# Where an RMSNorm's factor is applied: ahead of the transposes, or behind the projections

## The chip, the cores and the metric
One NeuronCore of a Trainium2 chip runs the whole program. The metric is device microseconds of one execution; lower is better.

## The reference
A decoder trunk of two layers on 256 tokens of width 1024, float32. What matters here is the first norm of a layer and its projections:

```python
h = rms_norm(x, ln1_g[l])            # x * rsqrt(mean(x*x) + EPS) * gain
proj = h @ w_in[l]
qa, ka, va, qf, kf, vf, fz, gz = jnp.split(proj, split_points, axis=-1)
...
log_f = jax.nn.log_sigmoid(fz + b_forget[l])
gates = jax.nn.sigmoid(gz)
...
x = x + (g_a * ya + g_f * yf) @ w_o[l]
x = x + hierarchical_moe(rms_norm(x, ln2_g[l]), ...)
```

qa, ka, qf and kf are normalised per head and go into a differential and a forgetting attention; fz are eight forget logits per token, gz 2048 gates. The mixture of experts has 32 experts, two for each token. The norm's factor is one number per token, so it can be taken out of the product: proj[t] = factor[t] * ((x[t] * gain) @ w_in).

## The kernel before
Five engines run programs of their own, ordered by semaphores. In each layer:

**Into the layer.** Tokens lie on partitions, in two tiles t of 128. DVE forms mean(x*x)+EPS for each tile (`square_mean`, L816), POOL raises it to -1/2 (`power`, L541), DVE multiplies the rows by that factor into `hn` (`normed`, L823). PE transposes `hn`, 16 blocks of 128x128, two to a half bank (`transposes`, L1337); after every four blocks it signals one of four PSUM banks. ACT writes the high part of h with the gain as scale (L618), DVE the low part, that is the rest (L843): a product of two fp32 numbers is made from three fp32r products, high x high, high x low, low x high (`group3`, L1327 to L1329).

**Projections.** SP loads 14 weight chunks of 2 MB a layer in an order written out by hand (`front`): six of 512 columns for q, k and v, four of 512 gate columns, two output matrices, two halves of w_o. The first chunk of layer 0 comes in two halves. Each chunk is split in halves or quarters: ACT copies the high part (`split_hi`, L607), DVE subtracts for the low part (`split_lo`, L828). `project(j)` multiplies both token tiles by chunk j; ACT copies the result out of PSUM (L648), then splits chunk j+2. DVE squares q and k per head (L884), splits chunk j+2 and normalises and rotates the heads. After `project(1)` come the forget logits (eight rows on partitions 0 to 7, tokens in the free dimension), which DVE (`forget_bent`, L862 to L867) and ACT bend into log sigmoids; `project(3)` waits for them before its second tile.

**Attention.** Nineteen steps s. In the first sixteen, PE makes a score pair and one 128x256 block of gates, channels on partitions; ACT applies tanh straight from PSUM (L673), and PE reuses that bank two steps later. DVE masks and reduces the scores, scales the probabilities, copies the attention results out, and splits the remaining weights. Then come the output products, w_o, the residual and the router.

**Experts.** Sixteen pairs of experts; SP streams 6 chunks of 2 MB a pair into whatever buffer has become free. Each expert has room for 64 tokens. Code for more tokens stands behind a branch at the layer's end (`If(most > CAP)`), on PE with the first expert unrolled ahead of a loop over the others. After the last pair ACT (L744) and DVE (L1272) copy the residual rows back from PSUM.

```python
for t in range(TT):
    square_mean(NORM1, t)
for t in range(TT):
    normed(NORM1, t)
split_lo(0, 0, 2)
```

Of the kernel before, what the change touches and what calls it, by code (L numbers as in the profile page):

```python
# [37 lines left out]
P = 128  # L38
D = 1024
T = 256  # L40
# [99 lines left out]
def hybrid_trunk(nc, x, positions, ln1_g, w_in, b_forget, q_norm_diff_g, k_norm_diff_g, lam_q1, lam_k1, lam_q2,  # L140
                 lam_k2, subln_g, q_norm_fox_g, k_norm_fox_g, w_diff_out, w_fox_out, w_o, ln2_g, w_router_group,
                 b_router_group, w_router_expert, b_router_expert, w_exp_gate, w_exp_up, w_exp_down, out):
    with ExitStack() as ctx:
# [80 lines left out]
        qk_gain = sb("qk_gain", [P, 4, L, HD])  # L224

        lam_v = hT[:, 0:2, :].rearrange("p c t -> p (c t)").rearrange("p (i l d) -> p i l d", i=4, l=L)
        lam_p = hT[:, 2, :].rearrange("p (i l d) -> p i l d", i=2, l=L)
# [62 lines left out]
        meansq_ready, rstd_ready = sem("meansq_ready"), sem("rstd_ready")  # L290
        hn_ready, hT_psum, hT_act, hT_dve = sem("hn_ready"), sem("hT_psum"), sem("hT_act"), sem("hT_dve")
        h_hi_ready, h_lo_ready = sem("h_hi_ready"), sem("h_lo_ready")
# [278 lines left out]
        def _(act):  # L571
# [19 lines left out]
            act.wait_ge(gains_psum, 1)  # L591
            act.activation(gains[:, :], ps[:, 0, 0:2 * L * KD + L], ACT.Copy).then_inc(gains_sb, 1)

            for l in range(L):
                def split_hi(n, q, quarters):

                    if (l, n) == (0, 0):
                        act.wait_ge(*((w_first, 16) if q == 0 else front_full(l, n)))
# [12 lines left out]
                split_hi(0, 0, 2)  # L611
                if l:
                    split_hi(0, 2, 2)

                for b in range(4):
# [4 lines left out]
                    last.then_inc(h_hi_ready, 1)  # L620
                if l == 0:
                    split_hi(0, 2, 2)
                split_hi(1, 0, 2)
# [14 lines left out]
                for j in range(6):  # L638
                    for t in range(TT):
                        act.wait_ge(tok_psum, l * 12 + 2 * j + t + 1)  # L640
                        src = ps[:, token_bank(j, t), :]
                        if j < 2:
                            dst = qk_diff[:, j, t, :]
                        elif j < 4:
                            dst, src = qk_fox[:, j - 2, t, :, 0:HD], src.rearrange("p (m d) -> p m d", m=8)
                        else:
                            dst = val[:, t, 512 * (j - 4):512 * (j - 3)]
                        act.activation(dst, src, ACT.Copy).then_inc(tok_sb, 1)  # L648
                    if j < 5:
# [14 lines left out]
                for s in range(MAPS + 3):  # L664
                    if s < MAPS:
# [5 lines left out]
                                       accum_out=row_sum[:, s, 1:2]).then_inc(exp_done, 1)  # L671
                        act.wait_ge(gz_psum, l * 16 + s + 1)
                        act.activation(gT[:, s, :], ps[:, s % 2, 0:T], ACT.Tanh, scale=0.5).then_inc(gz_sb, 1)  # L673
                    if s == MAPS:
# [81 lines left out]
        def _(dve):  # L756
# [56 lines left out]
            for l in range(L):  # L813
# [5 lines left out]

                def normed(k, t):  # L820

                    dve.wait_ge(rstd_ready, l * len(STATS) + (k + t + 1))
                    dve.tensor_scalar(hn[:, t, :], xr[:, t, :], rstd[:, k + t, 0:1], None, ALU.mult).then_inc(hn_ready, 1)  # L823

                def split_lo(n, q, quarters):

                    dve.wait_ge(w_hi, l * SPLITS + (QUARTERS * n + (4 if (n, q) == (0, 2) else q + quarters)))
                    dve.tensor_tensor(part_of(ring_split, SLOT_OF[n], q, quarters), part_of(ring, SLOT_OF[n], q, quarters),  # L828
                                      part_of(ring_split, HI_SLOT[n], q, quarters).bitcast(F32),
                                      ALU.subtract).then_inc(w_lo, quarters)  # L830

                for t in range(TT):
                    if l == 0:
                        dve.wait_ge(x_loaded[t], 16)
                    square_mean(NORM1, t)
                for t in range(TT):
                    normed(NORM1, t)
                split_lo(0, 0, 2)

                for b in range(4):  # L840
                    dve.wait_ge(h_hi_ready, l * 4 + b + 1)
                    for c in (2 * b, 2 * b + 1):
# [110 lines left out]
                for s in range(MAPS + 3):  # L953
# [13 lines left out]
                    if u is not None:  # L967
# [308 lines left out]
                with dve.If(most > CAP):  # L1276
# [13 lines left out]
                    with dve.Fori(0, E) as e:  # L1290
# [4 lines left out]
                        for g in range(4):  # L1295
# [11 lines left out]
        def _(pe):  # L1307
# [10 lines left out]
            rows_n = 2 * L * KD + L  # L1318
            nc.tensor.transpose(ps[:, 0, 0:rows_n], stage[:, :], ident[0:rows_n, 0:rows_n]).then_inc(gains_psum, 1)
            pe.wait_ge(gains_sb, 1)  # L1320

# [10 lines left out]
            for l in range(L):  # L1332
                def transposes():
                    pe.wait_ge(hn_ready, l * 2 + 2)
                    for c in range(KD):
                        for t in range(TT):
                            last = nc.tensor.transpose(ps[:, c // 2, (c % 2) * T + t * P:(c % 2) * T + (t + 1) * P],  # L1337
                                                       hn[:, t, P * c:P * (c + 1)], ident[:, :])
                        if c % 2:
# [34 lines left out]

                project(1)
                pe.wait_ge(fz_w_lo, l + 1)
                group3(ps[0:FOX, 7, 0:T], [((w_fz_hi[:, c, :], w_fz_lo[:, c, :]), (h_hi[:, c, :], h_lo[:, c, :]))
# [53 lines left out]
                for s in range(MAPS + 3):  # L1431
                    if s < MAPS:
# [23 lines left out]
                    if s == MAPS:  # L1456
                        pe.wait_ge(subln_ready, l + 1)
                        pe.wait_ge(gz_sb, l * 16 + 16)
                        head_transposes(0)
# [228 lines left out]
                with pe.If(most > CAP):  # L1688
                    def over(e, first):
                        n = before * (4 * E) + 4 * e  # L1690
                        if first:
                            pe.wait_ge(x_back_dve, l * TT + TT)
                            pe.wait_ge(x_back_act, l * TT + TT)
                            pe.wait_ge(ov_rows, before * TT + TT)
                            for c in range(KD):
                                for t in range(TT):
                                    last = nc.tensor.transpose(ps[:, c // 2, T * (c % 2) + P * t:T * (c % 2) + P * (t + 1)],
                                                               over_rows[:, t, P * c:P * (c + 1)], ident[:, :])
                            last.then_inc(ov_hT_psum, 1)
                            pe.wait_ge(ov_hT_sb, before + 1)  # L1700
                        pe.wait_ge(ov_loaded, before * (48 * E) + 48 * e + 48)
                        for f in range(KF):
                            for i in range(2):
# [3 lines left out]
                            last.then_inc(ov_gu, 1)  # L1707
                        pe.wait_ge(ov_hid, n + 4)
                        if not first:
                            pe.wait_ge(ov_added, n)  # L1710
                        for g in range(4):
# [35 lines left out]
```

## Time and profile before

| | |
|---|---|
| median of 3 runs (lowest, highest) | 1347.88 us (1347.80, 1349.76) |
| the profiled execution, its own time | 1348.07 us |
| its span, first to last instruction | 1346.3 us |
| PE busy, share of the span | 1281.0 us, 95% (7793 matmuls, 7793 weight loads) |
| DVE busy | 492.5 us, 37% |
| ACT busy | 313.0 us, 23% |
| POOL busy | 74.1 us, 6% |
| DMA, mean | 346 GB/s; 428 GB/s in most slices of the expert stages |
| instruction queue q8 | 66 blocks, 1.08 MB |

Layer 0's mixing runs from 0 to about 220 us, its experts to 674, layer 1's mixing to about 890, its experts to 1340. The span and the device's own time differ by 1.77 us, which lies outside the first and last instruction. A busy share is a mean over stages with different limits; PE is counted busy during pipelined matmuls even where it isn't at full rate.

### The profile page before, as it was taken

The numbers are of one execution on the slowest core, as the hardware profiler recorded it, in microseconds if no ns is written. First come the engines' busy times: TensorE is split into PE (matmuls) and PEld (weight loads), VectorE is DVE, ScalarE is ACT, GpSimd is POOL, SyncE is SP. The second block draws the span as 40 slices with busy tenths as digits, with TensorE's granted clock in tenths as the row PEclk, the third lists the DMA queues.
The fourth block names the chain that finished last, engine by engine and source line by source line (L and its number), as shares of the span: only waits on it lengthen the run. The fifth ranks groups of instructions, "written<-read, shape, count | busy, mean of one in ns | idle before, by whom it ended". The sixth has DMA issues, their size and how long they took to land.

```text
span 1346.3 us, 18059 instructions
## 1 busy us (share of the span) xinstructions
PE 1281.0 (95%) x7793; PEld 751.6 (56%) x7793; DVE 492.5 (37%) x982; ACT 313.0 (23%) x506; POOL 74.1 (6%) x59
## 2 busy tenths in 40 slices
PE   6999999999999999999989999989999999998997
PEld 5889996444444444344368899954444444444432
DVE  6967674121112111121189676742111211111111
ACT  5556542101001100000155555321100010000001
POOL 1410003000000000000024000120000000000000
PEclk9999998999999999999989999989999999999999
DMA  8543549999999999999935335699999999999995
GB/s 247 200 175 126 188 180 402 428 427 427 428 426 427 427 427 427 428 428 425 410 129 188 125 126 188 254 416 427 427 428 427 428 427 426 427 427 427 428 423 233
DMA packets 67017, 465.67 MB, mean 346 GB/s; under 512 B 11090, under 2 KB 12148, under 8 KB 39284
## 3 DMA queue, kind: packets, MB, share of 16 engines
q1 hardware_dynamic: 66000, 464.15, 83.8%
q8 instruction: 66, 1.08, 0.3%
q10 hardware_dynamic: 932, 0.28, 0.1%
q14 instruction: 19, 0.16, 0.0%
HBM read 463.37 MB, written 1.05 MB: 345 GB/s over the span
## 4 chain that ended last, share of the span: by engine, by line
PE 77%; DMA 19%; DVE 2%; issue 1%; ACT 0%; DVEq 0%; POOL 0%; SPq 0%; ACTq 0%
PE ps L1578 35%; DMA ring<-in_w_exp_gate_dram 8%; PE ps L1313 8%; PE ps L1327 8%; DMA ring<-in_w_exp_up_dram 8%; PE ps L1329 8%; PE ps L1328 8%; PE ps L1675 3%; DMA vq<-in_w_exp_gate_dram 2%; PE ps L1648 2%; PE ps L1635 1%; DMA ring<-in_w_in_dram 1%; PE ps L1471 1%; PE ps L1408 1%; PE ps L1553 0%
## 5 line engine op out<-in xcount | busy, mean ns | idle before, releaser
L1578 PE MATMUL ps<-ring,qkd 128*64 128x512 f32 x1216 | 346.6, 602 | 15.3 <-DMA ring<-in_w_exp_gate_dram 7.2
L1578 PEld LDWEIGHTS ps<-ring,qkd 128*64 128x64 f32 x1216 | 110.2, 138 | 161.0 <-issue 160.7
L1327 PE MATMUL ps<-ring_split 128*128 128x256 f32 (+1 forms) x448 | 153.6, 343 | 3.1 <-DVE ring_split L843 2.7
L1578 PE MATMUL ps<-ring,qkT 128*64 128x512 f32 x512 | 155.8, 595 | 0.0
L1329 PE MATMUL ps<-ring_split 128*128 128x256 f32 (+1 forms) x448 | 148.1, 331 | 0.0
L1328 PE MATMUL ps<-ring_split 128*128 128x256 f32 (+1 forms) x448 | 148.0, 330 | 0.0
L828 DVE TENSOR_TENSOR ring_split<-ring,ring_split 128x2048 fp32r<-128x2048 f32 (+1 forms) x62 | 127.7, 2083 | 7.1 <-ACT ring_split L607 7.1
L1201 DVE SCALAR_TENSOR_TENSOR qkT_split<-ps,slot_gate,qkd_split 128x512 fp32r<-128x512 f32 x64 | 48.1, 751 | 207.9 <-ACT qkd_split L735 207.9
L1167 DVE TENSOR_TENSOR pick<-slot_no,place 128x128 bf16<-128x128 f32 x64 | 15.8, 288 | 253.1 <-PE ps L1313 253.0
L607 ACT ACTIVATE ring_split<-ring 128x2048 fp32r<-128x2048 f32 (+1 forms) x60 | 106.1, 1794 | 6.1 <-DMA ring<-in_w_in_dram 6.1
L1183 DVE SCALAR_TENSOR_TENSOR qkT<-ps,slot_rstd,qkT 128x512 f32<-128x512 f32 x32 | 36.2, 1130 | 193.5 <-PE ps L1578 193.5
L730 ACT ACTIVATE qkT<-ps,slot_rstd 128x512 f32<-128x512 f32 x32 | 22.0, 687 | 322.7 <-DVE pT_split L1195 322.7
L735 ACT ACTIVATE qkd_split<-ps,slot_gate 128x512 fp32r<-128x512 f32 x64 | 44.0, 687 | 227.2 <-PE ps L1578 198.4
L1313 PE MATMUL ps<-pick,x_hi_mid 128*128 128x128 bf16 x1024 | 94.8, 222 | 1.3 <-DVE pick L1167 1.3
L1327 PEld LDWEIGHTS ps<-ring_split 128*128 128x128 f32 x448 | 85.6, 191 | 17.2 <-issue 4.8
L1313 PEld LDWEIGHTS ps<-pick,x_hi_mid 128*128 128x128 bf16 x1024 | 80.1, 99 | 26.1 <-issue 25.8
L1578 PE MATMUL ps<-qkT,qkd 128*64 128x512 f32 x224 | 88.5, 611 | 5.3 <-DMA ring<-in_w_exp_gate_dram 4.4
L1313 PE MATMUL ps<-pick,x_lo 128*128 128x128 bf16 x512 | 90.9, 222 | 0.0
L1328 PEld LDWEIGHTS ps<-ring_split 128*128 128x128 f32 x448 | 85.7, 191 | 7.9
L1329 PEld LDWEIGHTS ps<-ring_split 128*128 128x128 f32 x448 | 85.5, 191 | 7.8
L1578 PE MATMUL ps<-gT,qkd 128*64 128x512 f32 x192 | 84.6, 594 | 4.5 <-DMA xr_hT<-in_w_exp_gate_dram 3.6
L1578 PE MATMUL ps<-vq,qkd 128*64 128x512 f32 x224 | 86.5, 601 | 1.5 <-DMA ring<-in_w_exp_gate_dram 1.5
(261 smaller groups left out, 1803.3 us busy)
## 6 DMA issues: line engine op xcount, KB each, us to landing
ring<-in_w_exp_down_dram SPq DMA_DIRECT2D x40, 2048.0 KB, 30.9
ring<-in_w_exp_gate_dram SPq DMA_DIRECT2D x38, 2048.0 KB, 25.9
ring<-in_w_exp_up_dram SPq DMA_DIRECT2D x38, 2048.0 KB, 32.7
ring<-in_w_in_dram SPq DMA_DIRECT2D x19, 2048.0 KB, 8.9
qkT<-in_w_exp_gate_dram SPq DMA_DIRECT2D x8, 2048.0 KB, 27.2
vq<-in_w_exp_up_dram SPq DMA_DIRECT2D x8, 2048.0 KB, 24.4
gT<-in_w_exp_up_dram SPq DMA_DIRECT2D x6, 2048.0 KB, 22.2
xr_hT<-in_w_exp_up_dram SPq DMA_DIRECT2D x6, 2048.0 KB, 27.3
```

Of the source, the lines that this page charges most:

```text
L607: act.activation(part_of(ring_split, HI_SLOT[n], q, quarters), part_of(ring, SLOT_OF[n], q, quarters), ACT.Copy).then_inc(w_hi, quarters)
L735: act.activation(down_hi[h], ps[:, work_bank(r, 1 - h), :], ACT.Copy, scale=slot_gate[:, :]).then_inc(down_hi_ready, 1)
L828: dve.tensor_tensor(part_of(ring_split, SLOT_OF[n], q, quarters), part_of(ring, SLOT_OF[n], q, quarters), part_of(ring_split, HI_SLOT[n], ...
L1183: dve.scalar_tensor_tensor(out=hid.rearrange("p (c q) -> p c q", c=KF), in0=ps[:, work_bank(r, 1), :].rearrange("p (q c) -> p c q", c=KF), ...
L1201: dve.scalar_tensor_tensor(out=down_lo[h], in0=ps[:, work_bank(r, 1 - h), :], scalar=slot_gate[:, :], in1=down_hi[h].bitcast(F32), op0=ALU ...
L1313: last = mm(out_ap, a, b, start=(i == 0), stop=(i == len(pairs) - 1))
L1327: mm(out_ap, a_hi, b_hi, start=(i == 0), stop=False)
L1328: mm(out_ap, a_hi, b_lo, start=False, stop=False)
L1329: last = mm(out_ap, a_lo, b_hi, start=False, stop=(i == len(parts) - 1))
L1578: last = mm(ps[half, bank, :], a[:, half], b[e], start=(i == 0), stop=(i == len(parts) - 1))
L1648: done = mm(ps[half, work_bank(r, 1 - h), :], hidT[:, f, half], w[:, e, c, 512 * h:512 * (h + 1)], start=(f == 0), stop=(f == KF - 1))
L1675: last = mm(ps[:, SUM_BANK + 2 * t + h, :], spread[:, P * t:P * (t + 1)], part[h], start=False, stop=stop and part is down_lo)
```

## The change
The residual rows are transposed as they are, and the high and low parts hold x times gain. The factor is applied later, at three places: ACT's copy of q, k and v takes it as its scale (tokens on partitions there); DVE multiplies each gate block by a row of factors into SBUF ahead of the tanh, and the forget logits too. The row of factors, alike on all partitions, is made by PE: ones times a diagonal matrix of factors, which DVE forms from the identity. PE frees a gate bank when DVE has multiplied, not when ACT has done the tanh. In layer 1 the mean square follows the split of chunk 1. The first chunk's splits are in quarters; in layer 0 they come behind h's parts, in layer 1 they alternate with them. The transposed gains go to another bank. In the overflow code on PE, one loop over all 32 experts replaces the unrolled first expert and the loop over 31.

```diff
 # ACT
-                split_hi(0, 0, 2)
                 if l:
-                    split_hi(0, 2, 2)
+                    split_hi(0, 0, 1)
+                    split_hi(0, 1, 1)
+                else:
+                    act.wait_ge(gains_sb, 1)
...
-                if l == 0:
-                    split_hi(0, 2, 2)
+                for q in range(2 if l else 0, QUARTERS):
+                    split_hi(0, q, 1)
...
-                        act.activation(dst, src, ACT.Copy).then_inc(tok_sb, 1)
+                        if j == 0:
+                            act.wait_ge(rstd_ready, l * len(STATS) + NORM1 + t + 1)
+                        act.activation(dst, src, ACT.Copy, scale=rstd[:, NORM1 + t, 0:1]).then_inc(tok_sb, 1)
...
-                        act.wait_ge(gz_psum, l * 16 + s + 1)
-                        act.activation(gT[:, s, :], ps[:, s % 2, 0:T], ACT.Tanh, scale=0.5).then_inc(gz_sb, 1)
+                        act.wait_ge(gz_scaled, l * 16 + s + 1)
+                        act.activation(gT[:, s, :], gT[:, s, :], ACT.Tanh, scale=0.5).then_inc(gz_sb, 1)
 # DVE
-                for t in range(TT):
-                    if l == 0:
+                if l == 0:
+                    dve.sem_inc(ov_added, 4)
+                    for t in range(TT):
                         dve.wait_ge(x_loaded[t], 16)
-                    square_mean(NORM1, t)
-                for t in range(TT):
-                    normed(NORM1, t)
-                split_lo(0, 0, 2)
+                        square_mean(NORM1, t)
 
                 for b in range(4):
+                    if l:
+                        split_lo(0, b, 1)
                     dve.wait_ge(h_hi_ready, l * 4 + b + 1)
...
-                split_lo(0, 2, 1)
-                split_lo(0, 3, 1)
+                if l == 0:
+                    for q in range(QUARTERS):
+                        split_lo(0, q, 1)
                 split_lo(1, 0, 2)
                 split_lo(1, 2, 2)
+                if l:
+                    for t in range(TT):
+                        square_mean(NORM1, t)
...
+                for t in range(TT):
+                    dve.wait_ge(rstd_ready, l * len(STATS) + NORM1 + t + 1)
+                    last = dve.tensor_scalar(rstd_diag[:, t, :], ident[:, :], rstd[:, NORM1 + t, 0:1], None, ALU.mult)
+                last.then_inc(diag_ready, 1)
...
                 def forget_bent():
+                    dve.wait_ge(rb_psum, l + 1)
+                    dve.tensor_copy(rstd_row, ps[:, 6, 0:T])
+                    done()
                     dve.wait_ge(fz_psum, l + 1)
-                    dve.tensor_scalar(fz_z[:, :], ps[0:FOX, 7, 0:T], bf[:, bass.ds(l, 1)], None, ALU.add)
+                    dve.tensor_tensor(fz_z[:, :], ps[0:FOX, 7, 0:T], rstd_row[0:FOX, :], ALU.mult)
+                    done()
+                    dve.tensor_scalar(fz_z[:, :], fz_z[:, :], bf[:, bass.ds(l, 1)], None, ALU.add)
...
+                    if s < MAPS:
+                        dve.wait_ge(gz_psum, l * 16 + s + 1)
+                        dve.tensor_tensor(gT[:, s, :], ps[:, s % 2, 0:T], rstd_row, ALU.mult).then_inc(gz_scaled, 1)
                     u = last_unit(s - 3)
...
-                done()
+                dve.drain().then_inc(x_whole, 1)
 # PE
-            pe.wait_ge(gains_sb, 1)
...
-                    pe.wait_ge(hn_ready, l * 2 + 2)
+                    if l:
+                        pe.wait_ge(x_whole, l)
+                    else:
+                        for t in range(TT):
+                            pe.wait_ge(x_loaded[t], 16)
...
-                                                       hn[:, t, P * c:P * (c + 1)], ident[:, :])
+                                                       xr[:, t, P * c:P * (c + 1)], ident[:, :])
...
                 project(1)
+                pe.wait_ge(diag_ready, l + 1)
+                for t in range(TT):
+                    last = group(ps[:, 6, P * t:P * (t + 1)], [(ones_r[:, :].bitcast(F32), rstd_diag[:, t, :])])
+                last.then_inc(rb_psum, 1)
...
-                            pe.wait_ge(gz_sb, l * 16 + s - 1)
+                            pe.wait_ge(gz_scaled, l * 16 + s - 1)
...
-                    over(0, True)
-                    with pe.Fori(1, E) as e:
-                        over(e, False)
+                    with pe.Fori(0, E) as e:
...
```

## Rows read from the trace of the kernel before
**Rows 1.** The page: the chain that ended last, by engine
```profile
PE 77%; DMA 19%; DVE 2%; issue 1%; ACT 0%; DVEq 0%; POOL 0%; SPq 0%; ACTq 0%
```
**Rows 2.** The chain in order of time (start us, us, what): one weight wait
```profile
585.62 40.62 DMA ring<-in_w_exp_up_dram
```
**Rows 3.** Who PE waited for, 683 to 880 us
```profile
PE ps L1327 <- DVE qkd_split L946: 1.8, 1, 1.8
PE ps L1327 <- DVE ring_split L828: 0.5, 1, 0.5
```
**Rows 4.** Timeline of the start (start us, us, engine, line, operation)
```profile
7.83 0.18 ACT L592 ACTIVATE gains<-ps 128x34 f32<-128x34 f32 x1
...
10.04 1.91 ACT L607 ACTIVATE ring_split<-ring 128x2048 fp32r<-128x2048 f32 x1 [2.03 <-DMA ring<-in_w_in_dram]
...
15.19 0.79 PE L1327 MATMUL ps<-ring_split 128*128 128x512 f32 x1 [2.68 <-DVE ring_split L843]
...
20.70 3.72 ACT L607 ACTIVATE ring_split<-ring 128x2048 fp32r<-128x2048 f32 x2 [3.61 <-DMA ring<-in_w_in_dram]
```
**Rows 5.** The chain in order of time, start: two of its matmuls
```profile
17.27 0.43 PE ps L1328
...
22.38 0.23 PE ps L1328
```
**Rows 6.** Timeline of the boundary between the layers
```profile
673.57 1.29 DVE L1272 COPY xr_hT<-ps 128x512 f32<-128x512 f32 x2 [0.80 <-issue]
...
674.06 0.60 ACT L744 ACTIVATE xr_hT<-ps 128x512 f32<-128x512 f32 x1 [0.83 <-PE ps L1675]
674.58 3.71 ACT L607 ACTIVATE ring_split<-ring 128x2048 fp32r<-128x2048 f32 x2
675.39 1.23 DVE L816 CUSTOM_DVE_ANT_0 hn<-xr_hT 128x1024 f32<-128x1024 f32 x1 [0.53 <-issue]
...
676.70 2.29 POOL L541 TENSOR_TENSOR rstd<-meansq,minus_half 128x1 f32<-128x1 f32 x2 [454.71 <-DVE meansq L816]
...
678.21 1.58 DVE L823 TENSOR_SCALAR hn<-xr_hT,rstd 128x1024 f32<-128x1024 f32 x2 [0.43 <-POOL rstd L541]
...
679.84 3.45 PE L1337 MATMUL ps<-ident,hn 128*128 128x128 f32 x16 [5.82 <-DVE hn L823]
680.99 3.27 ACT L618 ACTIVATE ring_split<-ps,gains 128x256 fp32r<-128x256 f32 x8 [2.70 <-PE ps L1337]
681.90 3.33 DVE L843 SCALAR_TENSOR_TENSOR ring_split<-ps,gains,ring_split 128x256 fp32r<-128x256 f32 x8
...
686.50 0.47 PE L1327 MATMUL ps<-ring_split 128*128 128x512 f32 x1 [0.47 <-DVE ring_split L828]
```
**Rows 7.** Groups of instructions by form, 0 to 900 us, and one score pair
```profile
L735 ACT ACTIVATE qkd_split<-ps,slot_gate 128x512 fp32r<-128x512 f32 x32 | 22.0, 687 | 114.5 <-PE ps L1578 99.3 <-PE ps L1648 15.2
...
L828 DVE TENSOR_TENSOR ring_split<-ring,ring_split 128x1024 fp32r<-128x1024 f32 x12 | 14.4, 1217 | 0.0
...
L992 DVE COPY hn<-ps 128x256 f32<-128x256 f32 x8 | 3.4, 425 | 9.6 <-PE ps L1313 9.6
...
96.37 0.92 PE L1313 MATMUL ps<-qkT 64*128 64x128 f32 x4
```
**Rows 8.** Timeline of layer 0's projections
```profile
61.28 4.52 DVE L828 TENSOR_TENSOR ring_split<-ring,ring_split 128x2048 fp32r<-128x2048 f32 x2
...
64.56 0.50 PE L1327 MATMUL ps<-ring_split 128*128 128x512 f32 x1
```
**Rows 9.** Busy time in layer 0's attention (us, engines with instructions, clock, DMA)
```profile
93.00:161.00 68.00, 68.00 (x529) 63.98 (x527) 49.15 (x103) 40.92 (x102) 1.64 (x1) 1.00 0.39 144
```
**Rows 10.** DMA queues (packets, MB, share), 676 to 677 us
```profile
q8 instruction: 1, 0.02, 7.7%
```
**Rows 11.** PE at the boundary (us, PE busy, granted clock, DMA)
```profile
679.00:682.00 3.00, 2.16 (x10) 0.50 0.31 115
...
683.00:684.00 1.00, 1.00 (x7) 1.00 0.00 0
```

More of the change, by code:

```diff
@@ L224, in hybrid_trunk @@
         qk_gain = sb("qk_gain", [P, 4, L, HD])
+        rstd_row = hT[:, 3, :]
+        rstd_diag = pT[:, :, :].rearrange("p a b -> p (a b)")[:, 4 * TT * 8 * HALF:4 * TT * 8 * HALF + TT * P].rearrange(
+            "p (t s) -> p t s", t=TT)
         lam_v = hT[:, 0:2, :].rearrange("p c t -> p (c t)").rearrange("p (i l d) -> p i l d", i=4, l=L)
@@ L290, in hybrid_trunk @@
         meansq_ready, rstd_ready = sem("meansq_ready"), sem("rstd_ready")
-        hn_ready, hT_psum, hT_act, hT_dve = sem("hn_ready"), sem("hT_psum"), sem("hT_act"), sem("hT_dve")
+        x_whole, diag_ready, rb_psum, gz_scaled = sem("x_whole"), sem("diag_ready"), sem("rb_psum"), sem("gz_scaled")
+        hT_psum, hT_act, hT_dve = sem("hT_psum"), sem("hT_act"), sem("hT_dve")
         h_hi_ready, h_lo_ready = sem("h_hi_ready"), sem("h_lo_ready")
@@ L591, in _ @@
             act.wait_ge(gains_psum, 1)
-            act.activation(gains[:, :], ps[:, 0, 0:2 * L * KD + L], ACT.Copy).then_inc(gains_sb, 1)
+            act.activation(gains[:, :], ps[:, 7, 0:2 * L * KD + L], ACT.Copy).then_inc(gains_sb, 1)
             for l in range(L):
@@ L597, in split_hi @@
                     if (l, n) == (0, 0):
-                        act.wait_ge(*((w_first, 16) if q == 0 else front_full(l, n)))
+                        act.wait_ge(*((w_first, 16) if q < 2 else front_full(l, n)))
                     elif q == 0:
@@ L818, in square_mean @@
                                              accum_out=meansq[:, k + t, 0:1]).then_inc(meansq_ready, 1)
-                def normed(k, t):
-                    dve.wait_ge(rstd_ready, l * len(STATS) + (k + t + 1))
-                    dve.tensor_scalar(hn[:, t, :], xr[:, t, :], rstd[:, k + t, 0:1], None, ALU.mult).then_inc(hn_ready, 1)
                 def split_lo(n, q, quarters):
-                    dve.wait_ge(w_hi, l * SPLITS + (QUARTERS * n + (4 if (n, q) == (0, 2) else q + quarters)))
+                    dve.wait_ge(w_hi, l * SPLITS + (QUARTERS * n + q + quarters))
                     dve.tensor_tensor(part_of(ring_split, SLOT_OF[n], q, quarters), part_of(ring, SLOT_OF[n], q, quarters),
@@ L1318, in _ @@
             rows_n = 2 * L * KD + L
-            nc.tensor.transpose(ps[:, 0, 0:rows_n], stage[:, :], ident[0:rows_n, 0:rows_n]).then_inc(gains_psum, 1)
-            pe.wait_ge(gains_sb, 1)
+            nc.tensor.transpose(ps[:, 7, 0:rows_n], stage[:, :], ident[0:rows_n, 0:rows_n]).then_inc(gains_psum, 1)
             def group3(out_ap, parts, before=None):
@@ L1375, in _ @@
                 project(1)
+                pe.wait_ge(diag_ready, l + 1)
+                for t in range(TT):
+                    last = group(ps[:, 6, P * t:P * (t + 1)], [(ones_r[:, :].bitcast(F32), rstd_diag[:, t, :])])
+                last.then_inc(rb_psum, 1)
+                pe.wait_ge(gains_sb, 1)
                 pe.wait_ge(fz_w_lo, l + 1)
@@ L1457, in _ @@
                         pe.wait_ge(subln_ready, l + 1)
-                        pe.wait_ge(gz_sb, l * 16 + 16)
+                        pe.wait_ge(gz_scaled, l * 16 + 16)
                         head_transposes(0)
@@ L1688, in _ @@
                 with pe.If(most > CAP):
[L1689 to L1700, printed above, removed]
+                    pe.wait_ge(x_back_dve, l * TT + TT)
+                    pe.wait_ge(x_back_act, l * TT + TT)
+                    pe.wait_ge(ov_rows, before * TT + TT)
+                    for c in range(KD):
+                        for t in range(TT):
+                            last = nc.tensor.transpose(ps[:, c // 2, T * (c % 2) + P * t:T * (c % 2) + P * (t + 1)],
+                                                       over_rows[:, t, P * c:P * (c + 1)], ident[:, :])
+                    last.then_inc(ov_hT_psum, 1)
+                    with pe.Fori(0, E) as e:
+                        n = before * (4 * E) + 4 * e + 4
                         pe.wait_ge(ov_loaded, before * (48 * E) + 48 * e + 48)
+                        pe.wait_ge(ov_hT_sb, before + 1)
                         for f in range(KF):
@@ L1707, in over @@
                             last.then_inc(ov_gu, 1)
-                        pe.wait_ge(ov_hid, n + 4)
-                        if not first:
-                            pe.wait_ge(ov_added, n)
+                        pe.wait_ge(ov_hid, n)
+                        pe.wait_ge(ov_added, n)
                         for g in range(4):
```

## The prediction, made before the change was run

> **What bounds the kernel now.** I read the page's chain first, then the chain in order of time, PE's waits, the two places where PE starts a layer, and the stretches in between. The chain that ended last is 77% PE and 19% DMA [rows 1]. The DMA share lies in the experts: a weight wait there is up to 40.62 us long [rows 2], so the second half of an expert stage runs at the pace of its weights. Those weights are requested as the mixing stage frees buffers. A layer therefore ends later or earlier by as much as its mixing stage does, and what counts is PE's time in mixing. There PE hardly waits: from 683 to 880 us twice, 2.3 us together [rows 3]. What is left to win is the way into a layer, where PE waits for the norm.
>
> At the start PE's first projection begins at 15.19 [rows 4]. The first half weight chunk is split from 10.04 on, high part (ACT, 1.91 us) and then low part (DVE), before h's low parts. From 15.19 until 20.6 the matmuls stand 0.43 us apart, later 0.23 [rows 5]: half rate, which the recorded clock of that stretch doesn't show. At the layer boundary the last copy of the residual starts at 673.57; mean square, power, scaling, transposes, ACT's high and DVE's low parts follow, and the last four chunks of the first projection start at 686.50 [rows 6].
>
> **Boundary of layer 1: the gain.** Removed: the power (2.29 us) and the two scalings (1.58) ahead of the transposes. The mean square now follows the splits of chunk 1. PE's signal is the drain after which DVE started its mean square, so about 675.4. Sixteen transposes take 3.45 us, the first bank is done at 676.3. ACT splits two quarters from 674.58; a half chunk takes 1.91 us [rows 4], so 676.5. Its eight high parts take 3.27 us, so banks end at 677.3, 678.2, 679.0, 679.8, and the last two quarters at 680.9 and 681.85. DVE alternates a quarter (1.15 us from start to start, 1.22 alone [rows 7]) with a bank of low parts (3.33/4 = 0.83): 676.8, 678.2, 679.35, 680.2; then it waits for ACT's third quarter, 680.9; 682.05, 682.9, 684.05, 684.9. PE's last two chunks (six matmuls of 0.228) then end at 686.3. Before, twelve from 686.50 ended at 689.25. Gain 2.9 us.
>
> The mean square is now issued at about 689.3 and ends at 691.7, and two powers on POOL take 2.3 us, so the factors are there at 691.9 and 693.0. ACT's first token copy would be ready at 686.4 and waits 5.5 us for them; behind it in ACT's queue stand the second copy and the split of chunk 2, which starts at 693.7 instead of 695.5. The second projection occupies PE until 702.7, so nobody is late. DVE's wait for the power, with the diagonals, holds only the first square sums, which need the copies anyway. POOL has nothing else then. No DMA is added or moved, so SP's queue keeps its order.
>
> **Added on PE**, once a layer: two 128-column fp32 matmuls to spread the factors. The nearest row is a score pair: 384 columns in 0.92 us [rows 7]; 256 of them, 0.5 (0.3 to 0.6). In layer 1 it is on the path.
>
> **Layer 0: a gain that DVE takes back.** PE transposes before the weights arrive. ACT does the eight high parts first, after its copy of the gains (8.0 to 11.2), a quarter to 12.2, DVE its low part to 13.4: PE starts 1.8 us earlier. If the matmul rate rises as much later as it did, that is the gain; between 0.9 and 2.6 with an earlier or later rise. But the second chunk arrives at 20.70 [rows 4] in either kernel, and DVE splits it, makes the constants and starts the query norms after that. Its chain gets longer: 0.2 for scaled copies (0.69 us for a scaled 128x512 eviction, 0.60 for a plain one [rows 6, 7]), and in the forget branch a 128x256 copy out of PSUM (0.425 [rows 7]) with its drain and one more addition (about 0.35 with drain): 0.85. So DVE's split of chunk 4, started at 61.28, starts at 62.3 and its first half (2.26 us of 4.52) is done at 64.6. PE begins that projection at 64.56 [rows 8]. PE arrives earlier and waits: layer 0 changes by +0.1 us (between -1.0, if nothing of DVE's addition shows, and +0.5 if a drain costs twice that). The spread matmuls are hidden there behind this wait. The diagonals (two 128x128 products on DVE, under one 128x256 copy each) lie where DVE waits for the token copies: 0, and if that cover goes, 0.4.
>
> **Attention: nothing, by this count.** Sixteen times a layer DVE multiplies a gate block from PSUM, priced at 0.425 by the copy of that shape [rows 7] (bounds 0.3 to 0.55), and ACT's tanh reads SBUF instead; ACT, busy for 40.92 of 68 us there, has room for it and for the scaled copies [rows 9]. DVE is busy for 49.15 of 68 us; 6.8 more make 55.95, 82%. In DVE's order the multiply waits for PE's gate block, and the attention copy and a weight split stand behind it; PE reuses the bank two steps later, and scores too have a step of slack. I estimate from these durations that the tightest split keeps some 2 us. Cost 0, bound +2 per layer. If the cover goes, 13.6 us in two layers is at stake (below).
>
> **Overflow code.** The trace has no instruction of it, so it only has to be jumped over. At 676 to 677 us a block of instructions lands on instruction queue q8 (PE's, by its 1.08 MB on the page), while weights still arrive [rows 10]. PE is idle there anyway; in the new kernel it would start 1.2 us earlier than that. If the target must still be fetched, transposes start at 676.6 and the sequence above ends at 687.25, a gain of 2.0 instead of 2.9. The Trainium skill (Runtime: NRT & Kernel Launch, section Instruction fetch mechanics) says that a taken branch out of the fetched window waits for a fetch; by that rule the sum is 0.9 us worse wherever the halved jump still leaves the window, and the block in that row fits it without proving it. I take 0: half the code is jumped.
>
> **Clock at the boundary.** Between 679 and 682 us the granted clock is 0.50 after PE's rest, and 1.00 from 683 on [rows 11], so the transposes paid for the rise. In the new kernel the transposes come at once, but the first eight chunks come in bursts with 0.6 to 1.1 us between them. Bounds: 0, and 2.7, half of the 5.4 us at half rate of the start. I take 0, the nearer row. The skill's rule (TensorE: Matmul & The Clock Gate, section HAM oscillation) speaks against the change: waits between bursts can bring the clock down again; by it the sum would lose up to all of the gain.
>
> **Sum.** Layer 0 +0.1, boundary -2.9, spread +0.5, rest 0: -2.3. The profiled execution took 1348.07 (span 1346.3 and 1.77 around it), 0.19 above the median 1347.88; off that median, 1345.6 us.
>
> **Rivals.**
> A, the forecast: 0.45, itself 1344.8 to 1346.6.
> B, more is kept: half of the 1.0 us that DVE had to spare in layer 0, and 1.0 of the 1.3 us that DVE idles in my boundary sequence. For it: every duration of DVE is rounded up. Against it: DVE is the later engine in both. 1344.1; 0.25.
> C, the boundary's gain goes into the jump and the clock: 0.9 from the fetch, or 1 to 2 from the clock, 1346.5 to 1347.6. For it: both stand in rows 10 and 11; against it: half the code, shorter rests. 0.20. That the shorter code does nothing belongs here.
> D, slower: in attention DVE's queue becomes the bound. Place: the gate multiply ahead of the attention copy and split. It decides once DVE is over some 2 us late, for example if a multiply with its wait takes 0.8 instead of 0.425. Half of 13.6 us on PE: 1352.4. For it, DVE's queue is in order and gets sixteen waits; against it, 82% busy. 0.10.
>
> A measurement of this kernel tells 0.2%, 2.7 us, from no change: faster is below 1345.2. B and 0.13 of A: 0.38 faster. The rest of A and C: 0.52 same. D: 0.10 slower. The range leaves out D and the outer ends of B: 1343.6 to 1348.0.
>
> **What would show it.** Transposes at about 675.5, the first projection ending near 691.8 instead of 695.0, DVE's low split of chunk 4 as PE's releaser at about 64.6 in layer 0, no new PE wait between 93 and 161, the clock at 1.00 from 683 on. It is wrong if PE waits for the gate multiply, if layer 0's experts start over 0.5 us earlier or later, or if transposes start after 676.

## The result, and the profile after

The changed kernel took 1340.72 us (median of four runs, 1338.61 to 1342.53), the kernel before 1348.82 in the same comparison: ratio 0.9939, 95% interval [0.9923, 0.9955], 8.1 us less. Faster, the way the sum pointed (the forecast itself gave 0.38 to a measurable gain and 0.52 to none), but three and a half times its 2.3 us. Two later comparisons of the same program, below, gave 0.9964 [0.9952, 0.9977] and 0.9967 [0.9954, 0.9979], so 4.5 to 4.9 us. Of the 5.8 us by which the first comparison went beyond the sum, some 3.4 didn't come back and 2.4 did; both parts have to be accounted for.

DVE, ACT and PE are VectorE, ScalarE and TensorE; DVEq is DVE's sequencer. The page after: span, busy time, and the chain by engine, which answers to [rows 1].

```profile
span 1340.7 us, 18124 instructions
...
PE 1279.5 (95%) x7801; PEld 750.5 (56%) x7801; DVE 503.7 (38%) x1020; ACT 315.2 (24%) x510; POOL 72.5 (5%) x59
...
PE 71%; DMA 22%; DVE 3%; ACT 1%; issue 1%; DVEq 1%; POOL 1%; SPq 0%; ACTq 0%
```

PE's share of the chain fell from 77 to 71%, DMA's rose from 19 to 22%. These shares differ between executions too: a second profile of the kernel before has 79 and 16%, two more of the change 72 and 21%, 75 and 18%. VectorE has 121 instructions in the attention window 93 to 161 us where it had 103 [rows 9], and is busy 54.68 us of 68 (forecast 55.95):

```profile
93.00:161.00 68.00, 68.00 (x533) 64.29 (x532) 54.68 (x121) 40.51 (x102) 1.64 (x1) 1.00 0.37 137
```

Whom PE waited for from 655 to 880 us after, which answers to [rows 3] (us in total, times, longest), and the boundary's timeline, which answers to [rows 6]:

```profile
PE ps L1345 <- DVE qkd_split L962: 1.8, 1, 1.8
PE ps L1359 <- DVEq L1321: 1.4, 1, 1.4
PE ps L1345 <- DVE ring_split L846: 1.3, 2, 1.1
```

```profile
670.54 1.29 DVE L1291 COPY xr_hT<-ps 128x512 f32<-128x512 f32 x2 [0.79 <-issue]
...
671.04 0.60 ACT L752 ACTIVATE xr_hT<-ps 128x512 f32<-128x512 f32 x1 [0.84 <-PE ps L1702]
...
672.40 3.57 PE L1359 MATMUL ps<-ident,xr_hT 128*128 128x128 f32 x16 [1.40 <-DVEq L1321]
...
673.44 3.40 ACT L624 ACTIVATE ring_split<-ps,gains 128x256 fp32r<-128x256 f32 x8
674.31 0.88 DVE L846 SCALAR_TENSOR_TENSOR ring_split<-ps,gains,ring_split 128x256 fp32r<-128x256 f32 x2 [0.47 <-ACT ring_split L624]
...
679.89 0.50 PE L1345 MATMUL ps<-ring_split 128*128 128x512 f32 x1 [1.07 <-DVE ring_split L846]
...
681.81 0.50 PE L1345 MATMUL ps<-ring_split 128*128 128x512 f32 x1 [0.27 <-DVE ring_split L846]
```

The last copy of the residual ends at 671.83 and the transposes start at 672.40, 0.57 later; before, the copy ended at 674.86 and they started at 679.84, 4.98 later [rows 6]. The normalised rows, for which PE waited 5.82 us, no longer exist. ACT's high and DVE's low parts follow bank by bank, and PE's two late pieces (679.89 and 681.81) wait 1.07 and 0.27 us for DVE. To read the boundary's gain free of what came earlier, count from the end of the residual's copies to the transposes of the forget gate (these end the first four projections). They start here before, and here after:

```profile
730.34 0.29 PE L1383 MATMUL ps<-ident,xr_hT 8*128 8x8 f32 x2
```

```profile
724.69 0.29 PE L1410 MATMUL ps<-ident,xr_hT 8*128 8x8 f32 x2
```

That is 52.87 us in this trace, 52.89 and 52.45 in two further traces of the change, 55.47 in the trace before. Gain 2.6 to 3.0, spread matmuls included; the forecast had 2.9 less 0.5.

Layer 0, which answers to [rows 8]: DVE's split of chunk 4 and PE's start on it, of the changed kernel.

```profile
61.27 4.52 DVE L831 TENSOR_TENSOR ring_split<-ring,ring_split 128x2048 fp32r<-128x2048 f32 x2
...
63.70 0.47 PE L1345 MATMUL ps<-ring_split 128*128 128x512 f32 x1 [1.01 <-DVE ring_split L831]
```

Beside the profile shown ahead this is a gain, 63.70 against 64.56. That comparison misleads, and the experiments show why.

### The profile page after: what moved, and what is told of

Read it like the earlier page. It is cut to its first block, busy times and chain, and to the rows that moved or that the text cites. A ratio compares the mean times of both kernels' runs of the same rounds, so it can differ in the third digit from the quotient of the medians.

```text
span 1340.7 us, 18124 instructions
## 1 busy us (share of the span) xinstructions
PE 1279.5 (95%) x7801; PEld 750.5 (56%) x7801; DVE 503.7 (38%) x1020; ACT 315.2 (24%) x510; POOL 72.5 (5%) x59
## 3 DMA queue, kind: packets, MB, share of 16 engines
q8 instruction: 64, 1.05, 0.3%
HBM read 463.37 MB, written 1.05 MB: 346 GB/s over the span
## 4 chain that ended last, share of the span: by engine, by line
PE 71%; DMA 22%; DVE 3%; ACT 1%; issue 1%; DVEq 1%; POOL 1%; SPq 0%; ACTq 0%
PE ps L1605 34%; DMA ring<-in_w_exp_up_dram 12%; PE ps L1332 8%; PE ps L1345 7%; PE ps L1347 7%; PE ps L1346 7%; DMA ring<-in_w_exp_gate_dram 3%; DMA ring<-in_w_exp_down_dram 3%; PE ps L1702 3%; DMA vq<-in_w_exp_gate_dram 2%; PE ps L1675 2%; DMA ring<-in_w_in_dram 1%; PE ps L1662 1%; POOL rstd L545 1%; PE ps L1498 1%
## 5 line engine op out<-in xcount | busy, mean ns | idle before, releaser
L1605 PE MATMUL ps<-qkT,qkd 128*64 128x512 f32 x224 | 85.1, 594 | 4.8 <-DMA ring<-in_w_exp_gate_dram 4.4
```

Source lines behind the costliest of these rows:

```text
L1605: last = mm(ps[half, bank, :], a[:, half], b[e], start=(i == 0), stop=(i == len(parts) - 1))
```

## The experiments

The theory to begin with: the boundary gives what was worked out, and the excess lies in layer 0, whose first projections start earlier. The rivals: it is the shorter code, or it is which stretches were granted the lower clock. Twelve experiments ran, four at a time on one chip, each four beside 20 to 26 runs of the kernel before (medians 1347.00, 1347.86 and 1347.74).

**The change taken apart.** A flag for each layer chooses between its old and its new form, and the overflow code is the half-length one in all four: whole change, layer 1 alone, layer 0 alone, code alone.

```diff
+NEW = (False, True)
...
-act.activation(dst, src, ACT.Copy, scale=rstd[:, NORM1 + t, 0:1]).then_inc(tok_sb, 1)
+if NEW[l]:
+    act.activation(dst, src, ACT.Copy, scale=rstd[:, NORM1 + t, 0:1]).then_inc(tok_sb, 1)
+else:
+    act.activation(dst, src, ACT.Copy).then_inc(tok_sb, 1)
...
-if l:
+if not NEW[l]:
+    pe.wait_ge(hn_ready, OI[l] * 2 + 2)
+elif l:
     pe.wait_ge(x_whole, l)
```

> The whole change once more, beside the three parts below on one chip. By the terms of the prediction 2.3 us below the kernel before (ratio 0.998); by the result already seen about 8 us (0.994). The span of layer 0 from the first matmul to the residual's transposes should again be some 1 us shorter than before, the boundary of layer 1 some 3 us shorter.

> Only layer 1 has the new form; layer 0 is as before, the overflow code is the half-length one. If the terms of the prediction hold and the rest of the 8 us comes from layer 0, this run keeps 2.5 to 3 us. If the code's length is worth something, it keeps more, and the run with only the code shows the same excess. If the excess lies in which clock the boundary is granted, this run keeps 4 us or more and its trace shows the clock at its upper level in the first projection of layer 1.

> Only layer 0 has the new form; layer 1 is as before, the overflow code is the half-length one. If VectorE's queue pins the fifth chunk's split as predicted, the time is that of before within 0.5 us. If layer 0 keeps a gain because its first projections start earlier, it is 1 to 2 us below, and the projection of the fifth chunk starts that much earlier in the trace.

> Both layers are as before; only the overflow code is halved. By the prediction no change (at most 0.9 us). If the rest of the gain comes from the code's length (a shorter way to what follows a jump), it is 3 us or more below the kernel before, and gaps where no engine waits on another become shorter at the routers and at the layer's end.

Measured, against the kernel before on the same chip: whole 0.9964 [0.9952, 0.9977]; layer 1 alone 0.9970 [0.9959, 0.9982], 4.0 us; layer 0 alone 0.9984 [0.9974, 0.9995], 2.2 us; code alone 0.9993 [0.9984, 1.0003], 0.9 us. Less the code, layer 1's form is worth 3.1 and layer 0's 1.2, and the three make 5.2 beside the measured 4.9: they add up as far as these intervals tell. Layer 1 came near the forecast; its trace also has the full clock from 676 to 684 us, so this run doesn't exclude the rival of the clock. Layer 0's 1.2 and the code's 0.9 are inside their intervals of 0 or at their edge; the next traces tell more.

**Once more the kernel before, and the whole change with the old code.**

```diff
-with pe.Fori(0, E) as e:
-    n = before * (4 * E) + 4 * e + 4
...
+def over(e, first):
+    n = before * (4 * E) + 4 * e
...
+over(0, True)
+with pe.Fori(1, E) as e:
+    over(e, False)
```

> The kernel before, unchanged, against itself: the ratio is 1.000 within 0.1%. Its trace tells what one execution differs from another by. If the late start of the first profile (squares of the first query heads at 32.28 us, against 31.2 to 31.4 in the two runs that have the old form in layer 0) belongs to the longer overflow code, they start near 32.3 again; if it belongs to that one execution, near 31.3. If the boundary's half-rate stretch of 6.8 us belongs to the old form, it is 6.8 us again, with the new form at 3.4 us or less.

> Both layers in the new form, with the overflow code of before (unrolled first pass). If the code's length is worth nothing, as predicted, the time is that of the whole change, some 0.9964 of the kernel before. If it is worth the 0.8 to 1.4 us that the run with only the code points to, it is 0.997 to 0.9975.

The kernel before against itself: 1.0005 [0.9997, 1.0014]. With the old code the whole change is worth **nothing**: 1.0000 [0.9989, 1.0010]; either theory expected a gain. In its trace PE has one wait between 655 and 880 us that no engine ends (the view of waits, then the timeline of PE; "issue" stands for time in which the engine waited for nothing that the profile shows):

```profile
PE ps L1397 <- issue: 5.2, 1, 5.2
```

```profile
672.54 0.39 PE L1741 MATMUL ps<-qkT_split,pT_split 128*128 128x512 f32 x1
678.11 3.68 PE L1397 MATMUL ps<-ident,xr_hT 128*128 128x128 f32 x16 [5.19 <-issue]
```

After its last matmul of layer 0 PE executes nothing for 5.19 us, although the rows that it transposes were complete at 673.8: in this time it has to get past the overflow code. From the copies' end to the forget gate's transposes this run needs 56.74 us, 1.3 more than the old form and 3.9 more than the change with the short code. In the repeated kernel before, with the same long code, the same view shows an ordinary wait:

```profile
PE ps L1337 <- DVE hn L823: 5.8, 1, 5.8
```

A jump of 5.2 us after the last matmul would have ended some 0.6 us before these rows were there. So the old form **hid** the jump behind the norm; take the norm away, and the jump is what PE waits for, unless it gets shorter. That is why half the code alone moves the boundary by nothing (55.68 us in that run), the new form alone makes it 1.3 us longer, and both together make it some 2.8 us shorter. The Trainium skill (Runtime: NRT & Kernel Launch, section Instruction fetch mechanics) says that a taken branch whose target lies outside the fetched pages stalls until it has been fetched; the 5.19 us agree with it, and in the trace transfers of instruction blocks of 16 KB start on q8 at 675.5 and 678.8, on either side of the restart at 678.11. All three traces with the long code have two such blocks there, 3.3 us apart; those with half the code have one, those without it none. That half the length keeps the jump within PE's rest of 1.40 us is measured; where the limit lies is not.

The repeated profile also settles layer 0. In it the same two instructions as above stand here:

```profile
60.26 4.52 DVE L828 TENSOR_TENSOR ring_split<-ring,ring_split 128x2048 fp32r<-128x2048 f32 x2
...
62.87 0.50 PE L1327 MATMUL ps<-ring_split 128*128 128x512 f32 x1
```

DVE's split starts at 60.26 and PE's projection at 62.87, not 61.28 and 64.56 [rows 8]. In all four later traces with the old layer 0 PE starts there between 62.80 and 63.15. The profile that the forecast was worked from had its second weight chunk at 20.70 [rows 4] and full clock from 20.7 on; in the thirteen others the chunk is there between 19.45 and 19.82, and the clock is up by 19.2. Against the four, the new form starts between 63.51 and 63.88, some 0.7 us **later**; 0.4 of that is left when the normalised heads are transposed after the attention (159.66 to 160.07 old, 160.11 to 160.51 new). So the theory of an earlier layer 0 falls: the 1.0 us that the two first profiles show was the late weights of the one. The chain on DVE did grow as worked out: from the first squares to the split 28.99 us in the repeat, 29.85 after, 0.86 more (forecast 1.05).

**Is it DVE's queue that holds layer 0?** Two edits shorten it: ACT copies the row of factors, and negation and minimum become one instruction. The last kernel also puts chunk 4's split ahead of the third squares.

```diff
+act.wait_ge(rb_psum, l + 1)
+act.activation(rstd_row, ps[:, 6, 0:T], ACT.Copy).then_inc(row_sb, 1)
...
-dve.tensor_copy(rstd_row, ps[:, 6, 0:T])
-done()
...
-dve.tensor_scalar(fz_n[:, :], fz_z[:, :], -1.0, None, ALU.mult)
-done()
-dve.tensor_tensor(fz_n[:, :], fz_n[:, :], fz_z[:, :], ALU.min).then_inc(fz_bent, 1)
+dve.scalar_tensor_tensor(out=fz_n[:, :], in0=fz_z[:, :], scalar=-1.0, in1=fz_z[:, :], op0=ALU.mult,
+                         op1=ALU.min).then_inc(fz_bent, 1)
```

> The whole change, with 0.85 us less on VectorE's queue ahead of the fifth chunk's split: ScalarE copies the row of factors out of PSUM (0.49 us from start to start), and the negation and the minimum of the forget gate are one instruction (0.36 us). If VectorE's queue sets when the fifth projection of layer 0 starts, as the prediction has it, that split starts at some 60.35 us in place of 61.20 and the mixing is 0.85 us earlier. If something else sets it, nothing moves. In layer 1, where TensorE doesn't wait for that split, nothing either way.

```diff
+if j == 2:
+    split_lo(j + 2, 0, 2)
+    split_lo(j + 2, 2, 2)
 for t in range(TT):
     dve.scalar_tensor_tensor(out=sq[:, t], in0=heads[t], scalar=1.0 / HD, in1=heads[t],
                              op0=ALU.mult, op1=ALU.mult)
```

> As the run before, and the fifth chunk's split stands on VectorE's queue ahead of the third group's squares instead of behind them (2.8 us earlier). If VectorE's queue is what holds the fifth projection of layer 0, TensorE's wait there (3.4 us) goes and the mixing of layer 0 is 2.5 to 3.4 us earlier than in the whole change, as long as the third and fourth norms, 4.5 us later on VectorE, don't hold the score products; then less. In layer 1 within 0.3 us.

The whole change's rows in its second profile, then those with the shorter queue:

```profile
61.20 4.52 DVE L855 TENSOR_TENSOR ring_split<-ring,ring_split 128x2048 fp32r<-128x2048 f32 x2
...
63.63 0.47 PE L1383 MATMUL ps<-ring_split 128*128 128x512 f32 x1 [1.01 <-DVE ring_split L855]
```

```profile
60.45 4.52 DVE L858 TENSOR_TENSOR ring_split<-ring,ring_split 128x2048 fp32r<-128x2048 f32 x2
...
62.88 0.47 PE L1383 MATMUL ps<-ring_split 128*128 128x512 f32 x1 [0.33 <-DVE ring_split L858]
```

The split moves by 0.75 us and PE's start by 0.75. DVE's queue holds it. (The 3.4 us in the expectations are PE's wait at the very start, before 12.97 us, misread in the view of waits; at chunk 4 PE waits 1.01 us in the change and 0.33 here.) Time: 0.9951 [0.9938, 0.9964], the lowest ratio of the later comparisons, though by these intervals it can't be told from the change itself. The reordered one is no better: 0.9968 [0.9958, 0.9979]. The split starts at 57.65, PE doesn't wait for it any more and begins that projection at 62.73, 0.15 earlier. But the norms, which are later by the split's time, now hold DVE's copies of the transposed heads, and PE waits for those (PE's waits, 12 to 100 us; in the run with the shorter queue alone there is no such line):

```profile
PE ps L1480 <- DVE qkT L996: 1.2, 1, 1.2
```

The forget heads' transposes start at 88.38 us, against 87.16 with the shorter queue alone.

**The whole change a third time, the jump gone altogether, and the attention's margin.** Two kernels leave out the overflow path's code on every engine (it computes the experts for tokens beyond an expert's capacity, of which these inputs have none). The last one makes the gate multiplication twice.

```diff
-with pe.If(most > CAP):
+if False:
```

```diff
+dve.tensor_tensor(gz_twice[:, :], ps[:, s % 2, 0:T], rstd_row, ALU.mult)
 dve.tensor_tensor(gT[:, s, :], ps[:, s % 2, 0:T], rstd_row, ALU.mult).then_inc(gz_scaled, 1)
```

> The whole change a third time. So far 0.9939 and 0.9964; if what separates the two is which stretches of an execution are granted the lower clock, this one lies between, near 0.996, and each 0.001 of mean granted clock goes with some 0.5 us. If the first value was the true one, 0.994.

> The whole change without the code of the overflow path, on all engines (it isn't executed with these inputs, but an engine has to get past it). If the half-length code has taken away all that the jump cost, the time is that of the whole change within 1 us. If TensorE or VectorE still lose time at the jump, 1 us or more below it.

> The kernel before without the code of the overflow path, on all engines. In the old form TensorE waits 5.8 us at the boundary of layer 1 for the normalised rows, which covers the 5.2 us that it lost at the jump in the new form with the long code: so no gain there. If the half-length code alone gains its 0.8 to 1.7 us at the end of the program, where the output's store landed in 4.0 to 4.2 us in place of 4.7 to 6.0, this run has 4.0 us there and is 1 to 2 us below the kernel before. If the length is worth nothing in the old form, 0.

> The whole change with VectorE's multiplication of each gate map made twice (once into a tile that nobody reads), 32 times 0.42 us more in all. If the attention hides this operation, as the forecast has it, the time is that of the whole change within 0.5 us. If VectorE is at its limit there, as the rival on the slower side has it, 2 us or more above it in each layer.

The whole change: 0.9967 [0.9954, 0.9979]. Without overflow code 0.9965 [0.9953, 0.9978]: as far as these intervals tell, half the length had taken away all that the jump cost. The trace still shows half a microsecond of it, on DVE:

```profile
672.28 1.29 DVE L1291 COPY xr_hT<-ps 128x512 f32<-128x512 f32 x2 [0.79 <-issue]
...
673.67 1.97 PE L1359 MATMUL ps<-ident,xr_hT 128*128 128x128 f32 x16 [0.93 <-DVEq L1321]
```

The transposes follow the copies by 0.10 us here and by 0.57 in the change, where DVE has to get past its own overflow code before it signals that the rows are whole. (The kernel with the doubled multiplication, below, has that code and 0.10 us as well, so it depends on more than the length.) The old form without the code: 0.9991 [0.9982, 0.9999], 1.2 us, with the boundary at 55.12 us; as with the half-length code, most of the gain isn't there. What the traces show stands at the **end of the program**. From PE's last matmul to the end of the span the repeated kernel before takes 7.81 us, the one profiled first 6.48, the changed kernel 5.42, and 5.40 to 5.42 in every further trace of it; the old form has 6.01 with the new code alone and 5.30 without the code. So the change gains 1.1 to 2.4 us there. Of these 0.4 lie ahead of the output's store, which is issued 0.28 us after the last copy in the change and 0.67 after it in both profiles of before and with the new code alone; the difference is DVE's way past its overflow code. The rest is the store itself. The output's store in the repeat (packets after its issue by queue, and its landing):

```profile
q1 hardware_dynamic: 272, 1.05, 42.1%
q8 instruction: 1, 0.02, 0.9%
q14 instruction: 1, 0.01, 0.3%
```

```profile
out_dram<-xr_hT SPq DMA_DIRECT2D x1, 1024.0 KB, 6.0
```

and in the changed kernel (its whole list of queues after the store's issue, and the landing):

```profile
q1 hardware_dynamic: 272, 1.05, 59.6%
issues: line engine op xcount, KB each, median us to landing
out_dram<-xr_hT SPq DMA_DIRECT2D x1, 1024.0 KB, 4.0
```

Before, instruction blocks are still fetched after the store was issued, and it lands in 4.7 and 6.0 us; after, none, and it lands in 4.0. The same goes through the other traces: 4.7 with the old code, 4.2 with the new code alone (one block), 4.0 in all others. Whether the fetch delays the store, or both follow from something else, wasn't tried. The repeat's DMA records point to the fetch: all of the store's 272 packets but three have begun by 1345.1, and the last begins at 1346.81, after an instruction block that was moved from 1345.44 to 1346.39; in the changed kernel the last begins at 1339.94, 3.6 us after the issue.

With the gate multiplied twice: 0.9971 [0.9960, 0.9983], 0.4 us above the change's median in the same comparison, well within the intervals. Its two multiplications, by DVE's groups of instructions from 93 to 161 us, and PE's one wait from 88 to 165 us:

```profile
L1007 DVE TENSOR_TENSOR gT<-ps,xr_hT 128x256 f32<-128x256 f32 x16 | 6.6, 415 | 0.0
L1006 DVE TENSOR_TENSOR gz_twice<-ps,xr_hT 128x256 bf16<-128x256 f32 x16 | 6.6, 414 | 5.2 <-PE ps L1349 5.2
```

```profile
PE ps L1347 <- DVE qkd_split L963: 1.8, 1, 1.8
```

The second multiplication takes 6.6 us of DVE's time in that window, and PE's only wait is the 1.8 us for the heads' split that [rows 3] shows of layer 1. From the fifth projection to the transposes after the attention layer 0 takes 96.88 us, against 96.60 to 96.63 in the other traces with that form and order. The attention has room for this multiplication twice: 6.6 us more on DVE show by 0.25 us.

**The granted clock.** Half-rate stretches come and go between executions. The one at the old form's boundary doesn't; windows of the repeated kernel before, of the change, and of the change's third profile (us, busy time with instructions by engine, granted clock, DMA share, GB/s):

```profile
672.00:676.00 4.00, 1.42 (x5) 0.67 (x4) 2.67 (x4) 2.71 (x3) 0.00 (x0) 1.00 1.05 386
676.00:680.00 4.00, 0.34 (x2) 0.34 (x3) 3.50 (x7) 2.11 (x2) 2.29 (x2) 0.58 0.63 233
680.00:684.00 4.00, 4.00 (x20) 3.85 (x18) 4.00 (x7) 3.15 (x8) 0.00 (x0) 0.56 0.07 27
```

```profile
672.00:676.00 4.00, 3.60 (x17) 3.61 (x18) 2.91 (x4) 3.96 (x8) 0.00 (x0) 0.57 1.00 368
676.00:680.00 4.00, 2.92 (x13) 1.97 (x13) 3.28 (x7) 4.00 (x5) 0.00 (x0) 1.00 0.47 177
680.00:684.00 4.00, 3.73 (x16) 2.75 (x17) 4.00 (x5) 2.67 (x5) 0.00 (x0) 1.00 0.01 4
```

```profile
672.00:676.00 4.00, 2.15 (x13) 1.54 (x13) 2.43 (x4) 2.83 (x4) 0.00 (x0) 1.00 1.05 386
676.00:680.00 4.00, 2.87 (x18) 2.04 (x16) 3.37 (x6) 4.00 (x11) 0.00 (x0) 1.00 0.68 250
680.00:684.00 4.00, 3.19 (x12) 1.97 (x12) 3.84 (x6) 4.00 (x4) 0.00 (x0) 1.00 0.10 38
```

In every trace with the old boundary, and in the one with the old code, PE's rest of 5 to 6 us ahead of the transposes goes with 6.8 us at the lower level, 1.2 GHz; in the eight with the new form and a short jump or none, where PE rests 0.9 to 1.4 us, it is 3.4 us or nothing. Over the 179 runs a straight line through time and mean clock, with a level of its own for each of the thirteen series, falls by 0.46 us for each 0.001 of mean clock. At a clock of 0.986 its levels are 1346.8 before and 1342.7, 1342.9 and 1342.9 for the three series of the change: 4.0 us, each known to some 1 us. They are 1345.0 for the code alone, 1343.0 for layer 1 and 1344.9 for layer 0: beyond the code, layer 0's form is worth 0.1 us and not 1.2, which fits its trace. The four runs of the first comparison had a mean clock of 0.9905, the later two series 0.9870 and 0.9862, the runs of before in the later comparisons 0.9841. By that line 2.9 of the first 8.1 us are clock, and 1.0 to 1.3 of the later ones. Taking 3.4 or 6.8 us of half rate out of 1341 raises the mean by 0.0013 or 0.0025: that is about the rise of the later series, 0.0029 and 0.0021, but not that of the first, 0.0064. Why those four runs had so much more isn't settled.

## Why the prediction was wrong, point by point

Two terms that stood at nothing took the time out of the forecast's range: the end of the program, which the sum left out (1.1 to 2.4 us), and the clock, put at 0 with a loss as its only other bound (2.9 us of the first comparison, by the line above). The price of the jump was wrong as well, and only the last edit, the shorter code, kept it from taking the whole gain.

**Boundary of layer 1, -2.9 with +0.5 for the spread: right, on a condition that the text didn't see.** Transposes follow the residual's copies by 0.57 us (forecast 0.5 to 0.6), DVE and ACT alternate as written out, and some 2.8 us were gained net of the spread (forecast 2.4; the spread took 0.36 us from its start to the next matmul's in place of 0.5). No view shows PE waiting for the factors. The condition is the shorter code.

**Overflow code, 0: met at the boundary, for the wrong price, and wrong for the program.** It was priced as an instruction block that lands in PE's rest, with 0.9 us as the worst case. With the long code the jump costs 3.9 us at the new boundary, more than the whole gain. The rival "the boundary's gain goes into the jump" is what the change would have been without its last edit, at four times the rival's price. The clue was there: PE's 5.82 us for the normalised rows could hide another wait of that length, and a view of waits names only the one that ends last.

**The end of the program isn't in the sum at all: this step failed in all three comparisons.** The forecast followed the code to the boundary between the layers, but the program has to get past it a second time, after layer 1. There 1.1 to 2.4 us were gained, 0.4 ahead of the store and 0.7 to 2.0 in its landing.

**Layer 0, +0.1: right in mechanism, mis-sized.** DVE's queue holds PE's fifth projection, as its releaser and the 0.75 us experiment show. It costs 0.7 us there and 0.4 after the attention, because PE's old start, 64.56, was that of one late execution; others start at 62.8 to 63.15. Single executions also moved the sign "transposes at about 675.5": they started at 672.40, as the residual's copies ended 3.0 us earlier than in the profile before (671.83 against 674.86), but further traces of the change have these ends at 673.99 and 674.57, and the repeat of before at 674.68.

**Attention, 0: right**, and no wait of PE supports the rival on the slower side. The estimated margin of 2 us at the tightest split isn't measured as such; 6.6 us more work on DVE show by 0.25 us.

**Clock, 0: off in sign.** The bounds had only a loss. The half-rate stretch got shorter, 6.8 to 3.4 us or nothing, and the bursts of the first projection, with waits of 1.07 and 0.27 us between them, kept the upper level (1.00 from 680 to 684). That the first four runs had a still higher clock was luck for the time, and isn't explained.

By these sizes the sum is +0.4 to 0.7, -2.8, and -1.1 to -2.4: -3.2 to -4.8, where the two later comparisons measured -4.9 and -4.5, and -4.0 at equal clock. The first, -8.1 with an interval of some 2 us to either side, is -5.2 without its clock.

## What to carry to other kernels

When a wait is removed, ask what else was finishing under it, above all on the same engine: a jump over code that never runs took 5 us here and showed in no view until its cover was gone. Two edits that were worth 0 and 0.9 us alone were worth 4.5 to 4.9 together, so try them together and apart. And work a sum of one or two microseconds out of more than one profiled execution: here one late start of the weights and a few thousandths of the mean clock were each as large as the terms.

## What the runs showed of the hardware that wasn't expected

A branch over some code that isn't executed stopped PE for 5.19 us; with half of that code PE rested 1.40 us there and with none 0.93, and the times of the two can't be told apart. DVE's way past its own part of that code took 0.5 us at one place and 0.1 at another. An output store of 1 MB landed (in fourteen traces) in 4.0 us when no instruction block was fetched behind its issue, and in 4.2 to 6.0 when one or two were. The mean granted clock of one program differs between executions (0.981 to 0.987 before, 0.982 to 0.992 after), and 0.46 us of time go with each 0.001.
